# Two key branches as one run of steps, with the gate features computed bank by bank between the steps and silu built from an exponential and a reciprocal

## The chip, the cores and the metric

One core of one Trainium2 chip runs the whole program. The metric is the device time of one execution in microseconds (us). TensorE (PE) does the matmuls and its weight loads (PEld), VectorE (DVE) and ScalarE (ACT) the elementwise work, GpSimd (POOL) some of it, and SyncE (SP) issues the DMAs.

## The reference

The program is one step of a small decoder trunk: an mLSTM layer and then a native sparse attention layer, for 512 prompt rows and 32 sample rows (8 sequences of 4). The change lies in the attention layer. Cut to what matters:

```
p = rmsnorm(x) @ w_in                       # queries q, gate features z, head gates g
z = p[..., B_ATT:4*B_ATT].reshape(b, s, 3, B_ATT)      # one z for each of three branches
o_sel = softmax(q @ k_sel + mask) @ v_sel   # selected branch (here every block is selected)
o_win = softmax(q @ k_win + mask) @ v_win   # window branch
y = (o * g[..., None]).reshape(b, s, 3, B_ATT) * silu(z)
y = sum(y, axis=2) @ w_out                  # over the three branches
return x + rmsnorm(y, norm_post)
```

silu(z) is z / (1 + exp(-z)). There are 16 query heads of width 64 in 4 key groups. A prompt row attends to the prompt rows up to itself; a sample row attends to 512 cached rows and to the new rows of its own sequence.

## The kernel before

The attention layer runs as stages, each an `nc.Block()` of five instruction streams (one for each engine), with all engines joined at its end: `stage_query`, `stage_cmp_branch` (the compressed branch, br 0), `stage_key_branch` twice (br 1 the selected branch, br 2 the window branch), and `stage_out`.

`stage_key_branch` (L2005) begins with the branch's gate features. `z_features` (L1789) computes one weight chunk as 8 banks: for each of 4 feature tiles and two halves of the rows (256, and 256 + 32 sample rows) 16 matmul pairs into one PSUM bank. `z_silu` (L1804) takes each bank on ACT with Silu into `k.z`. Two chunks make a branch. Then `turn_samples` (L1837) and `add_samples` (L1849) add the sample rows of the branch before.

Then come the steps. A step n is a pair of heads (`pairs`, L2029) of one query tile i of 128 rows; four steps are a unit, and the 32 steps of a branch run over i = 0 to 3 with two units (gp = 0, 1) for each i. The scores of step n have 128(i+1) columns. In step n each engine does in this order:

- PE: the scores A(n) into two banks (L2083, with the causal mask added at L2087), the sample work that falls to this step, the transposes T(n-1) of the exponentials of the step before (L2150), and, at the third step of a unit, the row factors Rc and the values O of the unit before (L2159, L2170).
- DVE: the two maxima of A(n) (`maximum`, L2238), sample work, one of the two copies of T(n-1) out of PSUM (`keep`, L2061), and at some steps `weights` (L2249, L2251) and `out` (L2256, L2262; the latter multiplies by `k.z`).
- ACT: the two exponentials of A(n) (L2210), sample work, and the other copy of T(n-1) (L2059).

The sample work takes two sequences in 8 steps: keys turned at steps 0 and 1 (L2096, copied by DVE at L2279), scores at step 2 (L2106 to L2118), weights turned at step 3 (L2126), values at step 4 (L2138). Its rows come by DMA from the cache (L2187, L2189), issued on SP once the values of the two sequences before are there.

PSUM banks 0 to 5 go round: `open_bank` (L103) takes the next of `k.nring` = 6 banks and makes PE wait until whoever reads the bank has released the use six openings earlier (`bank_free`). Banks 6 and 7 belong to O and Rc. All waits are semaphores, and each engine runs its list strictly in order. `Steps.then` makes an engine wait for its own last instruction.

Of the kernel before, what the change touches and what calls it, by code (L numbers as in the profile page):

```python
# [8 lines left out]
ALU = mybir.AluOpType  # L9
# [1779 lines left out]
def z_features(pe, k, br, c):  # L1789

    w = chunk(pe, k, CH_IN + 3 + 2 * br + c)
    for hh in range(HPG):
        for hf, (t0, t1) in enumerate(HALF):
            b, full = open_bank(pe, k, ("z", br, HPG * c + hh, hf))
            for kt in range(KD):
                for par in range(2):
                    x = 256 * par + DH * hh
                    m = pe.matmul(b[64 * par:64 * par + 64, 0:t1 - t0], w[:, kt, x:x + DH], k.xnT[:, kt, t0:t1],  # L1798
                                  start=kt == 0, stop=kt == KD - 1)
            m.then_inc(full, 1)  # L1800
    k.chunk_last[CH_IN + 3 + 2 * br + c] = k.bank_of[("z", br, HPG * c + HPG - 1, 1)]


def z_silu(act, k, br, c):  # L1804
    for t in range(HPG * c, HPG * c + HPG):
        for hf in range(2):
            b, free = full_bank(act, k, ("z", br, t, hf))
            m = act.activation(k.z[:, t, 256 * hf:256 * hf + 256], b[:, 0:256], ACT.Silu)  # L1808
            if hf:
                m = act.activation(k.zs[:, br % 2, t, :], b[:, 256:288], ACT.Silu)  # L1810
            m.then_inc(free, 1)
# [193 lines left out]
def stage_key_branch(nc, k, ctx, br):  # L2005
# [3 lines left out]
    def sb(name, shape, dt=F32):  # L2009
        return ctx.enter_context(nc.sbuf_tensor(f"{name}_{br}", shape, dt))  # L2010
# [15 lines left out]
    raw = k.arena[:, (NT + 1) * D:(NT + 1) * D + 4096].rearrange("p (s r x) -> p s r x", s=2, r=4)  # L2026
    block = ctx.enter_context(nc.Block())
    units = [(i, gp) for i in range(NT) for gp in range(2)]
    pairs = [(i, gp, hh) for i, gp in units for hh in range(HPG)]  # L2029
    NP, NU = len(pairs), len(units)  # L2030
    EVERY = NP // NQ
    KEYS, SCORES, TURNS, VALUES = (0, 1), 2, 3, 4
    v = br - 1
    ADDED = NU * v

    def two(n, stage):


        return n // EVERY if n < NP and n % EVERY == stage else None

    def head(n, par):
        i, gp, hh = pairs[n]
        return 8 * gp + HPG * par + hh

    def unit_at(n, behind):

        n -= behind
        return n // HPG if 0 <= n < NP and n % HPG == HPG - 1 else None
    def keep(eng, n, par):
        i, gp, hh = pairs[n]  # L2050
        u = n // HPG
        if hh == 0 and u >= 2:
            bank, c = k.bank_of[("O", br, u - 2)]
            eng.wait_ge(k.bank_full[bank], c)
        b, free = full_bank(eng, k, ("T", br, n, par))
        dst = PT[:, u % 2, par, 0:i + 1, hh, :]
        src = b[:, 0:128 * (i + 1)].rearrange("p (j q) -> p j q", q=128)
        if par:
            eng.activation(dst, src, ACT.Copy).then_inc(free, 1)  # L2059
        else:  # L2060
            eng.tensor_copy(dst, src).then_inc(free, 1)  # L2061

    max_no = {}
    for n in range(NP):
        for par in range(2):
            max_no["A", n, par] = k.maxima + len(max_no) + 1
        if two(n, SCORES) is not None:
            max_no["sA", two(n, SCORES)] = k.maxima + len(max_no) + 1
# [3 lines left out]
    def _(pe):  # L2072
        z_features(pe, k, br, 0)
        z_features(pe, k, br, 1)
        turn_samples(pe, k, br - 1)
        for n in range(STEPS):
            if n < NP:
                i, gp, hh = pairs[n]
                w = 128 * (i + 1)
                banks = [open_bank(pe, k, ("A", br, n, par)) for par in range(2)]  # L2080
# [8 lines left out]
            for a in range(2):  # L2089
                q = two(n, KEYS[a])  # L2090
                if q is not None:
                    pe.wait_ge(k.raw_slot[a], 16 * k.raw_loads(br, 2 * q + a))
                    for gp in range(2):
                        b, full = open_bank(pe, k, ("sK", br, 2 * q + a, gp))
# [4 lines left out]
            if q is not None:  # L2099
                for a in range(2):  # L2100
                    for gp in range(2):
                        drained(pe, k, ("sK", br, 2 * q + a, gp))
                b, full = open_bank(pe, k, ("sA", br, q))
                for a in range(2):
                    for g in range(G):
                        m = pe.matmul(b[32 * g:32 * g + 32, :], k.QS[:, 2 * q + a, g, :], KTs[a][g // 2],  # L2106
                                      start=a == 0, stop=a == 1)
                if br == 2:

# [3 lines left out]
                b, full = open_bank(pe, k, ("sN", br, q))  # L2113
                for a in range(2):
                    for g in range(G):
                        pe.matmul(b[32 * g:32 * g + 32, 0:S], k.QS[:, 2 * q + a, g, :], k.KT[:, v, g // 2, T:TA],
                                  start=a == 0, stop=a == 1)
                pe.matmul(b[:, 0:S], k.identb[:, :], k.newb[:, S * q:S * q + S], start=False, stop=True,  # L2118
                          skip_group_check=True).then_inc(full, 1)
            s = two(n, TURNS)  # L2120
            if s is not None:
                drained(pe, k, ("sA", br, s))
                drained(pe, k, ("sN", br, s))
                b, full = open_bank(pe, k, ("sT", br, s))
# [3 lines left out]
                b, full = open_bank(pe, k, ("sTn", br, s))  # L2128
                pe.transpose(b[0:S, 0:128], sP[:, T:TA], k.ident[:, :]).then_inc(full, 1)
            s = two(n, VALUES)  # L2130
            if s is not None:
                drained(pe, k, ("sT", br, s))
                drained(pe, k, ("sTn", br, s))
                b, full = open_bank(pe, k, ("sO", br, s))
# [5 lines left out]
                for g in range(G):  # L2140
                    m = pe.matmul(both[32 * g:32 * g + 32], sPT[0:S, T + 32 * g:T + 32 * g + 32],
                                  k.V[0:S, v, NT, DH * g:DH * g + DH].unsqueeze(1).to_broadcast([S, 2, DH]), start=False, stop=True)
                m.then_inc(full, 1)
            if TURN <= n < NP + TURN:
                i, gp, hh = pairs[n - TURN]
                for par in range(2):
                    drained(pe, k, ("A", br, n - TURN, par))
                    b, full = open_bank(pe, k, ("T", br, n - TURN, par))
# [4 lines left out]
            if u is not None:  # L2153
                i, gp = units[u]
                pe.wait_ge(k.rc_ready, ADDED + u + 1)
                b, full = open_at(pe, k, ("Rc", br, u), 7)
# [6 lines left out]
                for hh in range(HPG):  # L2163
                    for par in range(2):
                        drained(pe, k, ("T", br, HPG * u + hh, par))
                b, full = open_at(pe, k, ("O", br, u), 6)
# [8 lines left out]
    def _(sp):  # L2175
        for s in range(SB):
            if s == 2:
                fetch_samples(sp, k, br - 1)
                load_chunks(sp, k, CH_IN + 3 + 2 * br + NW, CH_IN + 5 + 2 * br + NW)
            if s >= 2 and s % 2 == 0:  # L2180
                bank, n = k.bank_of[("sO", br, s // 2 - 1)]
                sp.wait_ge(k.bank_full[bank], n)
            if br == 1:
                for pg in range(4):
                    page = sp.value_load(k.pages[0:1, 4 * s + pg:4 * s + pg + 1], min_val=0, max_val=k.cache_kv.shape[0] - 1)
                    src = k.cache_kv[bass.ds(page, 1)].rearrange("o (t r) s g d -> (o t) r (s g d)", r=4)[:, :, 2 * SLOT:4 * SLOT]
                    sp.dma_start(raw[32 * pg:32 * pg + 32, s % 2, :, :], src).then_inc(k.raw_slot[s % 2], 16)  # L2187
            else:
                sp.dma_start(raw[:, s % 2, :, :], k.cache_win[s].rearrange("(t r) a g d -> t r (a g d)", r=4)).then_inc(k.raw_slot[s % 2], 16)  # L2189
        sp.wait_ge(k.os_back, 16 * SB * br)  # L2190
        for s in range(SB):
            drained(sp, k, ("sO", br, s // 2))
            sp.dma_start(k.scratch[s], k.osb[:, s, :]).then_inc(k.os_stored, 16)

    @block.scalar
    def _(act):
        z_silu(act, k, br, 0)
        z_silu(act, k, br, 1)
        for n in range(STEPS):
            if n < NP:  # L2200
                i, gp, hh = pairs[n]
                w = 128 * (i + 1)
                for par in range(2):
                    act.wait_ge(k.mx_ready, max_no["A", n, par])
                    b, free = full_bank(act, k, ("A", br, n, par))
                    if n >= 2:
                        bank, c = k.bank_of[("T", br, n - 2, par)]
# [4 lines left out]
            s = two(n, SCORES)  # L2212
            if s is not None:
                act.wait_ge(k.mx_ready, max_no["sA", s])
                if s:
                    bank, c = k.bank_of[("sTn", br, s - 1)]
                    act.wait_ge(k.bank_full[bank], c)
                if NQ * v + s:
                    act.wait_ge(k.ss_used, NQ * v + s)
                b, free = full_bank(act, k, ("sA", br, s))  # L2220
                act.activation(sP[:, 0:T], b[:, :], ACT.Exp, bias=snmx[:, 2:3], accum_out=ss[:, 0:1]).then_inc(free, 1)
                b, free = full_bank(act, k, ("sN", br, s))
                act.activation(sP[:, T:TA], b[:, 0:S], ACT.Exp, bias=snmx[:, 2:3], accum_out=ss[:, 1:2]).then_inc(free, 1)
            if TURN <= n < NP + TURN:
# [3 lines left out]
    def _(dve):  # L2228
        st = Steps(dve, k.dve_step, k, "dve")
        add_samples(dve, k, st, br - 1)  # L2230

        def maximum(n):
            i, gp, hh = pairs[n]
            for par in range(2):
                b, _ = full_bank(dve, k, ("A", br, n, par))
                if n >= 4:
                    drained(dve, k, ("A", br, n - 4, par))
                dve.tensor_reduce(out=nmx[:, n % 4, par:par + 1], in_=b[:, 0:128 * (i + 1)], axis=AX.X, op=ALU.max,  # L2238
                                  negate=True).then_inc(k.mx_ready, 1)

        def weights(u):
            i, gp = units[u]
            for hh in range(HPG):
                for par in range(2):
                    drained(dve, k, ("A", br, HPG * u + hh, par))
            if u >= 2:
                bank, c = k.bank_of[("Rc", br, u - 2)]
                dve.wait_ge(k.bank_full[bank], c)
            st.then(dve.reciprocal(rc[:, u % 2, :], sm[:, i, 8 * gp:8 * gp + 8]))  # L2249
            g0 = H * br + 8 * gp  # L2250
            dve.tensor_tensor(rc[:, u % 2, :], rc[:, u % 2, :], k.gt[:, i, g0:g0 + 8], ALU.mult).then_inc(k.rc_ready, 1)  # L2251

        def out(u):
            i, gp = units[u]
# [396 lines left out]
```

## Time and profile before

| | us |
|---|---|
| median of 3 runs | 1652.17 (1650.09 to 1654.25) |
| the profiled execution, its own time | 1647.33 |
| span of that execution, first to last instruction | 1645.4 |
| gate features and sample turn of branch 1 | 1200.40 to 1260.27 |
| steps of branch 1, to the first matmul of the next stage | 1260.27 to 1388.29 |
| gate features and sample turn of branch 2 | 1388.29 to 1448.16 |
| steps of branch 2, to the first matmul of `stage_out` | 1448.16 to 1570.96 |

The times in the lower part are microseconds from the start of the span. Over the span PE is busy for 90%, DVE for 36%, ACT for 25%. The work that the change touches lies between 1200.40 and 1570.96, 370.56 us.

### The profile page before, as it was taken

To read this page: it belongs to the slowest core of one execution; us is meant where nothing else is said; L and a number is where in the kernel's file an instruction comes from. 1 tells how busy PE (TensorE), PEld (TensorE's weight loads), DVE (VectorE), ACT (ScalarE), POOL (GpSimd) and SP (SyncE) were. 2 spreads that over 40 slices of the span, in tenths; PEclk is the share of its full clock that TensorE was granted. 3 is DMA by queue.
4 is the path that set the end of the run, shared out by engine and by line. 5 is a ranking of instruction groups with operands and counts; after the bars stand their busy time and mean duration, and the time that the engine had idled before them with its cause. 6 is when DMAs were issued, how large, how long until landed. Compare 5 with 4: busy or idle time off the path is not lost. (4 is left out here: it accounts for less than half of the span.)

```text
span 1645.4 us, 23383 instructions
## 1 busy us (share of the span) xinstructions
PE 1483.0 (90%) x9205; PEld 1009.7 (61%) x9205; DVE 597.6 (36%) x1234; ACT 413.5 (25%) x1022; POOL 171.2 (10%) x229
## 2 busy tenths in 40 slices
PE   6998499999996699997995999999999898989887
PEld 5887265565653698444443999787676454755433
DVE  1534325665756431006112331004212563056604
ACT  4111133242411421004102231221002342144402
POOL 4000140413020000000102210100000001000000
PEclk9999699999998799999997999988999899999999
DMA  5110025767677423114823332020322321233021
GB/s 172 52 51 0 15 107 188 249 215 239 221 257 257 153 103 117 54 56 153 285 104 109 98 105 76 6 81 23 110 76 84 102 57 57 52 104 109 3 71 55
DMA packets 92739, 181.96 MB, mean 111 GB/s; under 512 B 10024, under 2 KB 24004, under 8 KB 91428
## 3 DMA queue, kind: packets, MB, share of 16 engines
q1 hardware_dynamic: 89382, 163.76, 30.3%
q0 software_dynamic: 3248, 16.72, 3.1%
q8 instruction: 74, 1.21, 0.3%
q14 instruction: 35, 0.28, 0.1%
HBM read 133.82 MB, written 54.95 MB: 115 GB/s over the span
## 5 line engine op out<-in xcount | busy, mean ns | idle before, releaser
L1798 PE MATMUL ps<-xnT,wring 128*64 128x256 f32 (+1 forms) x1536 | 178.2, 395 | 4.4 <-PEq L2427 3.0
L1798 PEld LDWEIGHTS ps<-xnT,wring 128*64 128x64 f32 x1536 | 125.3, 138 | 57.2 <-issue 7.4
L1197 PE MATMUL ps<-wring,arena 128*128 128x512 f32 x320 | 140.3, 599 | 3.2 <-PEq L2427 3.2
L357 PE MATMUL ps<-xnT,wring 128*128 128x288 f32 (+1 forms) x512 | 120.5, 397 | 1.1 <-PEq L2573 1.1
L1197 PEld LDWEIGHTS ps<-wring,arena 128*128 128x128 f32 x320 | 61.0, 192 | 82.7 <-issue 82.7
L1197 PE MATMUL ps<-wring,xcT 128*128 128x512 f32 x256 | 110.9, 594 | 0.0
L357 PEld LDWEIGHTS ps<-xnT,wring 128*128 128x128 f32 x512 | 97.8, 192 | 20.8 <-ACT xnT L277 1.2
L952 DVE SCALAR_TENSOR_TENSOR wring<-wring,nbw,ps 128x512 f32<-128x512 f32 x128 | 87.0, 740 | 64.7 <-PE ps L662 64.6
L2210 ACT ACTIVATE P<-ps,nmx 128x128 f32<-128x128 f32 (+3 forms) x128 | 66.4, 524 | 101.0 <-DVE nmx L2238 100.8
L1197 PEld LDWEIGHTS ps<-wring,xcT 128*128 128x128 f32 x256 | 48.3, 190 | 62.7 <-issue 62.7
L1128 PE MATMUL ps<-xh,wh 128*128 128x256 f32 (+1 forms) x256 | 75.2, 294 | 11.0 <-DVE wl L1161 11.0
L2238 DVE TENSOR_REDUCE nmx<-ps 128x1 f32<-128x128 f32 (+3 forms) x128 | 56.7, 484 | 60.0 <-PE ps L2087 54.7
L1129 PE MATMUL ps<-xl,wh 128*128 128x256 f32 (+1 forms) x256 | 74.8, 292 | 0.0
L1130 PE MATMUL ps<-xh,wl 128*128 128x256 f32 (+1 forms) x256 | 74.4, 290 | 0.0
L2083 PE MATMUL ps<-KT,Qp 64*128 64x128 f32 (+3 forms) x256 | 53.1, 489 | 18.2 <-ACT P L2210 17.8
L744 PE MATMUL ps<-vt,kw 128*128 128x512 f32 x128 | 69.1, 630 | 0.0
L1553 PE MATMUL ps<-cRh,cwh 128*128 128x384 f32 x192 | 66.9, 348 | 0.0
L1555 PE MATMUL ps<-cRh,cwl 128*128 128x384 f32 x192 | 65.0, 339 | 0.0
L1554 PE MATMUL ps<-cRl,cwh 128*128 128x384 f32 x192 | 65.0, 338 | 0.0
L1808 ACT ACTIVATE z<-ps 128x256 f32<-128x256 f32 x48 | 18.4, 384 | 170.5 <-PE ps L1798 170.5
L1722 PE MATMUL ps<-xnT,wring 128*128 128x256 f32 (+1 forms) x256 | 58.9, 393 | 2.2 <-PEq L2619 2.2
L1128 PEld LDWEIGHTS ps<-xh,wh 128*128 128x128 f32 x256 | 49.2, 192 | 11.2 <-DVE wl L1161 11.2
(433 smaller groups left out, 2370.1 us busy)
## 6 DMA issues: line engine op xcount, KB each, us to landing
wring<-in_state_C_dram SPq DMA_DIRECT2D x32, 1024.0 KB, 6.2
out_dram<-wring SPq DMA_DIRECT2D x32, 1024.0 KB, 8.2
wring<-in_a_w_up_dram SPq DMA_DIRECT2D x8, 2048.0 KB, 9.0
wring<-in_b_w_in_dram SPq DMA_DIRECT2D x8, 2048.0 KB, 9.0
wring<-in_a_w_down_dram SPq DMA_DIRECT2D x4, 2048.0 KB, 8.1
craw<-in_cache_kv_dram SPq DMA_DIRECT2D x64, 128.0 KB
arena<-in_cache_kv_dram SPq DMA_DIRECT2D x32, 256.0 KB, 3.8
arena<-in_cache_win_dram SPq DMA_DIRECT2D x8, 1024.0 KB, 6.3
```

The lines of the kernel that those rows point to most:

```text
L357: m = pe.matmul(b[:, 0:t1 - t0], w[:, kt, 128 * m4:128 * m4 + 128], k.xnT[:, kt, t0:t1], start=kt == 0, stop=kt == KD - 1)
L744: m = pe.matmul(b[:, :], keys, vt[:, j, :], start=j == 0, stop=j == NT - 1)
L952: dve.scalar_tensor_tensor(out=c, in0=c, scalar=nbws[:, h % 2, 2 * S + s:2 * S + s + 1], in1=b[:, :], op0=ALU.mult, op1=ALU.add).then_inc( ...
L1128: pe.matmul(out, w_hi, x_hi, start=kt == 0, stop=False)
L1129: pe.matmul(out, w_hi, x_lo, start=False, stop=False)
L1130: m = pe.matmul(out, w_lo, x_hi, start=False, stop=kt == KD - 1)
L1197: m = pe.matmul(b[0:n, 0:w.shape[2]], xT[:, 8 * half + kt, 128 * i:128 * i + n], w[:, kt, :], start=half == 0 and kt == 0, stop=half == ha ...
L1553: pe.matmul(b[:, 0:CROW], w_hi, r_hi, start=j == 0, stop=False)
L1554: pe.matmul(b[:, 0:CROW], w_hi, r_lo, start=False, stop=False)
L1555: m = pe.matmul(b[:, 0:CROW], w_lo, r_hi, start=False, stop=j == 15)
L1798: m = pe.matmul(b[64 * par:64 * par + 64, 0:t1 - t0], w[:, kt, x:x + DH], k.xnT[:, kt, t0:t1], start=kt == 0, stop=kt == KD - 1)
L2210: act.activation(P[:, n % 2, par, 0:w], b[:, 0:w], ACT.Exp, bias=nmx[:, n % 4, par:par + 1], accum_out=sm[:, i, h:h + 1]).then_inc(free, 1)
```

## The change

- Both key branches become one stage, `stage_keys`, with 64 steps and no join between the branches. The units run over branch v, then gp, then i (before: i, then gp).
- Only the first of the four chunks of gate features, (br 1, c 0), is computed ahead of the steps, with Silu as before. The other three (24 banks) are computed one bank at a time in the even steps 0 to 46: `z_bank` stands on PE after A(n) and the sample work and ahead of T(n-1).
- For these 24 banks ACT computes exp(-z) into `zt`, which takes the place of three mask tensors that are no longer needed, and DVE (`gate`, after its copy of T(n-1)) adds 1 with a cap, takes the reciprocal, multiplies by the bank into `k.z` (and `k.zs`), and then releases the bank.
- The sample rows of the branch before are added at step 10 and step 46. SP fetches the first of them ahead of the first key rows, loads the later weight chunks at the sample rounds 1, 3, 5 and 7, and stores and fetches the rows of the first branch at round 4. POOL gates them ahead of unit 9.

```diff
+def z_bank(pe, k, br, c, n):
+    w = chunk(pe, k, CH_IN + 3 + 2 * br + c)
+    hh, hf = n % HPG, n // HPG
+    t0, t1 = HALF[hf]
+    b, full = open_bank(pe, k, ("z", br, HPG * c + hh, hf))
+    for kt in range(KD):
+        for par in range(2):
+            x = 256 * par + DH * hh
+            m = pe.matmul(b[64 * par:64 * par + 64, 0:t1 - t0], w[:, kt, x:x + DH], k.xnT[:, kt, t0:t1],
+                          start=kt == 0, stop=kt == KD - 1)
+    m.then_inc(full, 1)
-def stage_key_branch(nc, k, ctx, br):
+def stage_keys(nc, k, ctx):
-    units = [(i, gp) for i in range(NT) for gp in range(2)]
+    units = [(v, i, gp) for v in range(2) for gp in range(2) for i in range(NT)]
-    EVERY = NP // NQ
+    EVERY = NP // (2 * NQ)
+    ROWS_BACK = {10: 0, 46: 1}
+    GATED_AT = 9
+    def gates_at(n):
+        if n % 2 or n >= 3 * NP // 4:
+            return None
+        c, m = n // (2 * 2 * HPG) + 1, n // 2 % (2 * HPG)
+        return (1 + c // 2, c % 2, m), ...
     @block.tensor
-        z_features(pe, k, br, 0)
-        z_features(pe, k, br, 1)
-        turn_samples(pe, k, br - 1)
+        z_features(pe, k, 1, 0)
         for n in range(STEPS):
+            if n in ROWS_BACK:
+                turn_samples(pe, k, ROWS_BACK[n])
...
+            if gates_at(n) is not None:
+                z_bank(pe, k, *gates_at(n)[0])
             if TURN <= n < NP + TURN:
...
     @block.sync
+        fetch_samples(sp, k, 0)
+        for q in range(2 * NQ):
...
+            if q in (1, 3, 5, 7):
+                c = CH_IN + 5 + NW + q // 2
+                load_chunks(sp, k, c, c + 1)
+            if q == NQ:
+                store_rows(0)
+                bank, n = k.bank_of[("osT", 0)]
+                sp.wait_ge(k.bank_full[bank], n)
+                fetch_samples(sp, k, 1)
+        store_rows(1)
     @block.scalar
+            if gates_at(n) is not None:
+                (br, c, m), _ = gates_at(n)
+                if n:
+                    act.wait_ge(k.gate_done, n // 2)
+                b, _ = full_bank(act, k, ("z", br, HPG * c + m % HPG, m // HPG))
+                w = 256 + S * (m // HPG)
+                act.activation(zt[:, 0:w], b[:, 0:w], ACT.Exp, scale=-1.0).then_inc(k.gate_exp, 1)
             if TURN <= n < NP + TURN:
                 keep(act, n - TURN, 1)
     @block.vector
+        def gate(n):
+            (br, c, m), before = gates_at(n)
+            t, hf = HPG * c + m % HPG, m // HPG
+            w = 256 + S * hf
+            dve.wait_ge(k.gate_exp, n // 2 + 1)
+            st.then(dve.tensor_scalar(zt[:, 0:w], zt[:, 0:w], 1.0, 3.0e38, ALU.add, ALU.min))
+            st.then(dve.reciprocal(zt[:, 0:w], zt[:, 0:w]))
+            b, free = full_bank(dve, k, ("z", br, t, hf))
+            if hf:
+                st.then(dve.tensor_tensor(k.zs[:, br % 2, t, :], b[:, 256:w], zt[:, 256:w], ALU.mult))
+            st.then(dve.tensor_tensor(k.z[:, t, 256 * hf:256 * hf + 256], b[:, 0:256], zt[:, 0:256], ALU.mult))
+            dve.sem_inc(free, 1)
+            dve.sem_inc(k.gate_done, 1)
...
             if TURN <= n < NP + TURN:
                 keep(dve, n - TURN, 0)
+            if gates_at(n) is not None:
+                gate(n)
```

## Rows read from the trace of the kernel before

**Rows 1.** Windows: sum of stretches 1260.27:1388.29, 1448.16:1570.96; us, then busy us by engine

```profile
sum 250.82, PE 212.45 PEld 122.18 DVE 149.01 ACT 105.15 POOL 20.25; mean PE 106.22 PEld 61.09 DVE 74.50 ACT 52.57 POOL 10.12
```

**Rows 2.** Windows by i, then tail; us, busy us (instructions) by engine, PEclk, DMA, GB/s

```profile
1448.16:1466.16 18.00, 15.70 (x181) 9.89 (x178) 10.48 (x37) 9.04 (x39) 0.00 (x0) 1.00 0.79 202
1466.16:1491.37 25.21, 21.88 (x218) 12.79 (x217) 16.87 (x46) 11.04 (x44) 2.53 (x2) 1.00 0.30 110
1491.37:1522.43 31.06, 28.06 (x242) 16.43 (x241) 19.71 (x46) 13.68 (x45) 2.53 (x2) 0.95 0.22 75
1522.43:1555.47 33.04, 29.41 (x252) 16.18 (x252) 21.83 (x43) 16.09 (x44) 2.53 (x2) 1.00 0.01 3
1555.47:1570.96 15.49, 9.45 (x56) 5.03 (x55) 5.87 (x10) 2.54 (x6) 2.53 (x2) 0.89 0.00 0
...
1308.86:1338.62 29.76, 26.62 (x241) 15.13 (x240) 19.58 (x46) 13.67 (x45) 2.53 (x2) 1.00 0.29 84
1371.41:1388.29 16.88, 11.03 (x57) 5.31 (x55) 5.87 (x10) 2.75 (x7) 2.53 (x2) 0.80 0.00 0
```

**Rows 3.** PE's waits in the steps of branch 1, and its i = 1 window (as rows 2)

```profile
PE ps L2096 <- DMA arena<-in_cache_kv_dram: 4.8, 4, 3.5
...
1277.73:1308.86 31.13, 25.69 (x217) 15.31 (x216) 17.02 (x46) 11.21 (x44) 2.53 (x2) 0.84 0.29 88
```

**Rows 4.** Timeline of PE: gate features of branch 2; start us, us, instructions, idle before

```profile
1388.29 58.89 PE L1798 MATMUL ps<-xnT,wring 128*64 128x256 f32 x512 [3.04 <-PEq L2427]
```

**Rows 5.** Timeline of PE: Rc, O, A, T of i = 1 steps, next A

```profile
1487.34 1.09 PE L2159 MATMUL ps<-ident,rc 128*64 128x128 f32 x16
1488.27 1.89 PE L2170 MATMUL ps<-PT,V 128*64 128x512 f32 x8
1490.08 0.70 PE L2083 MATMUL ps<-KT,Qp 64*128 64x256 f32 x4
...
1490.84 0.61 PE L2150 MATMUL ps<-ident,P 128*128 128x128 f32 x4
1491.37 0.92 PE L2083 MATMUL ps<-KT,Qp 64*128 64x384 f32 x4
```

**Rows 6.** Groups by line and form: line, engine, op, count; busy us, mean ns; idle

```profile
L1808 ACT ACTIVATE z<-ps 128x256 f32<-128x256 f32 x48 | 18.4, 384 | 170.5 <-PE ps L1798 170.5
L453 DVE TENSOR_SCALAR convt<-arena,vecs 128x568 f32<-128x568 f32 x16 | 9.2, 574 | 55.8 <-ACT arena L426 55.8
L1861 DVE TENSOR_TENSOR bmask<-ps,zs 128x256 f32<-128x256 f32 x2 | 0.8, 425 | 95.1 <-PE ps L1844 95.1
```

**Rows 7.** The same view: reciprocals and tensor-scalars of 8 and 16 columns

```profile
L1983 DVE RECIPROCAL csm<-csm 128x16 f32<-128x16 f32 x4 | 1.0, 252 | 0.1
L1982 DVE TENSOR_SCALAR csm<-csm 128x16 f32<-128x16 f32 x4 | 0.7, 175 | 0.1
L1983 DVE RECIPROCAL csm<-csm 128x8 f32<-128x8 f32 x1 | 0.2, 202 | 0.0
L1982 DVE TENSOR_SCALAR csm<-csm 128x8 f32<-128x8 f32 x1 | 0.2, 172 | 0.0
```

**Rows 8.** Timeline of DVE: two dependent products of 256 columns

```profile
1448.27 0.42 DVE L1861 TENSOR_TENSOR bmask<-ps,zs 128x256 f32<-128x256 f32 x1 [62.22 <-PE ps L1844]
1448.84 0.42 DVE L1863 TENSOR_TENSOR arena<-arena,bmask 128x256 f32<-128x256 f32 x1
```

**Rows 9.** Groups by form in the steps of branch 2, width 256

```profile
L2210 ACT ACTIVATE P<-ps,nmx 128x256 f32<-128x256 f32 x16 | 7.4, 470 | 12.4 <-DVE nmx L2238 12.4
L2238 DVE TENSOR_REDUCE nmx<-ps 128x1 f32<-128x256 f32 x16 | 6.0, 418 | 6.3 <-PE ps L2087 5.4 <-DVE tmp L2262 0.6 <-ACT P L2210 0.3
L2061 DVE COPY PT<-ps 128x256 f32<-128x256 f32 x8 | 3.3, 413 | 0.2 <-DVE osb L2304 0.2
```

**Rows 10.** Timeline of SP: issues during the gate features of branch 1

```profile
1201.12 10.20 SPq L2187 DMA_DIRECT2D arena<-in_cache_kv_dram  x8
1211.36 2.90 SPq L1825 DMA_DIRECT2D osall<-sample_rows  x8
```

More of the change, by code:

```diff
@@ L1786, in _, with z_silu_bank @@
         dve.memset(k.QS[:, :, :, :], 0.0).then_inc(k.q_clear, 1)
-def z_features(pe, k, br, c):
[L1791 to L1801, printed above, removed]
-def z_silu(act, k, br, c):
[L1805 to L1811, printed above, removed]
+def z_bank(pe, k, br, c, n):
[9 more added lines that the diff above has]
+    m.then_inc(full, 1)
+    k.chunk_last[CH_IN + 3 + 2 * br + c] = k.bank_of[("z", br, HPG * c + hh, hf)]
+def z_features(pe, k, br, c):
+    for n in range(2 * HPG):
+        z_bank(pe, k, br, c, n)
+def z_silu_bank(act, k, br, c, n):
+    t, hf = HPG * c + n % HPG, n // HPG
+    b, free = full_bank(act, k, ("z", br, t, hf))
+    m = act.activation(k.z[:, t, 256 * hf:256 * hf + 256], b[:, 0:256], ACT.Silu)
+    if hf:
+        m = act.activation(k.zs[:, br % 2, t, :], b[:, 256:288], ACT.Silu)
+    m.then_inc(free, 1)
+def z_silu(act, k, br, c):
+    for n in range(2 * HPG):
+        z_silu_bank(act, k, br, c, n)
 def z_ready(eng, k, br, c):
@@ L2112, in _ @@
                 m.then_inc(full, 1)
-                b, full = open_bank(pe, k, ("sN", br, q))
+                b, full = open_bank(pe, k, ("sN", q))
                 for a in range(2):
                     for g in range(G):
-                        pe.matmul(b[32 * g:32 * g + 32, 0:S], k.QS[:, 2 * q + a, g, :], k.KT[:, v, g // 2, T:TA],
+                        pe.matmul(b[32 * g:32 * g + 32, 0:S], k.QS[:, 2 * (q % NQ) + a, g, :], k.KT[:, q // NQ, g // 2, T:TA],
                                   start=a == 0, stop=a == 1)
-                pe.matmul(b[:, 0:S], k.identb[:, :], k.newb[:, S * q:S * q + S], start=False, stop=True,
+                pe.matmul(b[:, 0:S], k.identb[:, :], k.newb[:, S * (q % NQ):S * (q % NQ) + S], start=False, stop=True,
                           skip_group_check=True).then_inc(full, 1)
[L2120 to L2124, printed above, removed]
+            q = two(n, TURNS)
+            if q is not None:
+                drained(pe, k, ("sA", q))
+                drained(pe, k, ("sN", q))
+                b, full = open_bank(pe, k, ("sT", q))
                 for r in range(4):
@@ L2127, in _ @@
                 m.then_inc(full, 1)
-                b, full = open_bank(pe, k, ("sTn", br, s))
+                b, full = open_bank(pe, k, ("sTn", q))
                 pe.transpose(b[0:S, 0:128], sP[:, T:TA], k.ident[:, :]).then_inc(full, 1)
[L2130 to L2134, printed above, removed]
+            q = two(n, VALUES)
+            if q is not None:
+                drained(pe, k, ("sT", q))
+                drained(pe, k, ("sTn", q))
+                b, full = open_bank(pe, k, ("sO", q))
                 both = b[:, 0:2 * DH].rearrange("p (a d) -> p a d", a=2)
@@ L2153, in _ @@
             if u is not None:
-                i, gp = units[u]
-                pe.wait_ge(k.rc_ready, ADDED + u + 1)
-                b, full = open_at(pe, k, ("Rc", br, u), 7)
+                v, i, gp = units[u]
+                pe.wait_ge(k.rc_ready, u + 1)
+                b, full = open_at(pe, k, ("Rc", u), 7)
                 for hh in range(HPG):
@@ L2281, in _ @@
-            if s is not None:
-                if s:
-                    drained(dve, k, ("sN", br, s - 1))
-                b, _ = full_bank(dve, k, ("sA", br, s))
+            q = two(n, SCORES)
+            if q is not None:
+                if q:
+                    drained(dve, k, ("sN", q - 1))
+                b, _ = full_bank(dve, k, ("sA", q))
                 dve.tensor_reduce(out=snmx[:, 0:1], in_=b[:, :], axis=AX.X, op=ALU.max)
-                b, _ = full_bank(dve, k, ("sN", br, s))
+                b, _ = full_bank(dve, k, ("sN", q))
@@ L2287, in _ @@
                 st.then(dve.tensor_reduce(out=snmx[:, 1:2], in_=b[:, 0:S], axis=AX.X, op=ALU.max))
                 dve.tensor_reduce(out=snmx[:, 2:3], in_=snmx[:, 0:2], axis=AX.X, op=ALU.max, negate=True).then_inc(k.mx_ready, 1)
-            s = two(n, TURNS)
-            if s is not None:
-                if s:
-                    bank, c = k.bank_of[("sO", br, s - 1)]
+            q = two(n, TURNS)
+            if q is not None:
+                if q:
+                    bank, c = k.bank_of[("sO", q - 1)]
@@ L2301, in _ @@
+            if q is not None:
+                drained(dve, k, ("sN", q))
                 st.then(dve.tensor_tensor(ss[:, 2:3], ss[:, 0:1], ss[:, 1:2], ALU.add))
                 st.then(dve.reciprocal(ss[:, 2:3], ss[:, 2:3]))
-                b, free = full_bank(dve, k, ("sO", br, s))
-                st.then(dve.tensor_scalar(k.osb[:, 2 * s:2 * s + 2, :], b[:, 0:2 * DH].rearrange("p (a d) -> p a d", a=2),
+                if q % NQ == 0:
+                    dve.wait_ge(k.os_stored, 16 * SB * (q // NQ + 1))
+                b, free = full_bank(dve, k, ("sO", q))
+                s = 2 * (q % NQ)
+                st.then(dve.tensor_scalar(k.osb[:, s:s + 2, :], b[:, 0:2 * DH].rearrange("p (a d) -> p a d", a=2),
@@ L2425, in stage_attention @@
             stage_cmp_branch(nc, k, c)
-        for br in (1, 2):
-            with ExitStack() as c:
-                stage_key_branch(nc, k, c, br)
+        with ExitStack() as c:
+            stage_keys(nc, k, c)
     with ExitStack() as c:
```

168 lines of the change are left out of this document (82 added, 86 removed).

## The prediction

> **What bounds the kernel now.** I read the page's table of busy time first: PE is busy for 90% of the span, so either PE's work or its waits set the time. The windows come next, cut at the first matmul of each part. The change touches 370.56 us. Of these 250.82 are the steps of the two branches, with the tail after each, and in them PE is busy for 212.45 [rows 1]; the other 119.7 are the gate features and two short turns of sample rows, where PE never waits (16 banks in 58.89 us, 3.68 each [rows 4]).
>
> Busy is not the same as work, because in some stretches the granted clock was the lower level, 1.2 GHz instead of 2.4, and the same instructions took longer. The i = 1 window of branch 1 has a granted clock of 0.84 and PE busy for 25.69 where the same window of branch 2, at 1.00, has 21.88: 3.8 us. The i = 2 window of branch 2 (0.95) has 28.06 where branch 1 (1.00) has 26.62: 1.4 us. The tails (0.80 and 0.89) hold the last A, two T, Rc and O of i = 3. By the i = 1 steps, Rc takes 0.93 and O 0.9 for each key tile, A 0.76 and T 0.53 for two tiles [rows 5], so a tail is about 8 us of work at the full clock (an estimate), against 11.03 and 9.45 busy: 3.0 and 1.5 us [rows 2, 3]. Work is thus 212.45 - 9.7, about 202 us, and the steps lose 250.8 - 202 = 48.8 us to waits and to the lower clock. That is what the change can win. The largest pieces are the two tails (16.88 - 8 and 15.49 - 8, 16.4 us) and the wait for the first round of cache rows in branch 1 (4.8 us, with the lower clock behind it).
>
> **The change part by part.**
>
> *The matmuls.* None is added or removed. Three chunks of gate features, 24 banks x 3.68 = 88.3 us [rows 4], move from two blocks without waits into the steps, where PE does wait. If they covered every wait of steps 0 to 47 there would remain the 16 steps without them and the last tail. Half of the non-tail loss of branch 2 is (2.30 + 3.33 + 3.00 + 3.63 + 1.4)/2 = 6.8, and the tail 7.5 [rows 2]: 14.3 lost instead of 48.8, a gain of 34 us. That is the ceiling.
>
> *What is removed.* The first branch's tail goes: its 8 us of work join the stream, its 8.9 us of loss vanish. The wait for cache rows goes as well: between the values of one round and the keys of the next there are now two gate banks, 7.4 us more, against a longest wait of 3.5 [rows 3]. The Silu of 48 banks becomes an Exp for 24 of them; ACT's 0.38 us a bank [rows 6] I take as the same for Exp, between 0.3 and 0.5, the span of this row and the 256-column exponential of the steps (0.47 [rows 9]). It lies beside PE's transposes and is not last.
>
> *What DVE gets.* This is the price. For each bank DVE runs three or four dependent instructions: tensor_scalar with two operations, 574 ns for 568 columns [rows 6], so about 0.30 for 256; a reciprocal; a product of 0.425 [rows 6]; and between dependent ones 1448.84 - 1448.27 - 0.42 = 0.15 [rows 8]. No reciprocal of this width is in the trace. Its bounds: from 8 to 16 columns a reciprocal grows from 202 to 252 ns, 6.25 ns a column, while a tensor_scalar on the same data grows from 172 to 175 [rows 7]. Carried on, 256 columns take 0.252 + 240 x 0.00625 = 1.75 us, and 288 take 1.95. The lower bound is the maximum's 418 ns [rows 9], if width costs nothing special; the upper 2.3, if the growth has not yet reached its final slope. I take 1.75, since the only rows of this operation carry that slope. A gate is then 0.30 + 0.15 + 1.75 + 0.15 + 0.42 + 0.2 to the release = 3.0 us, and 3.5 for a bank with sample rows, which adds a product and 32 columns.
>
> The Trainium skill speaks against the change here: "VectorE: DVE Perf Modes", section "First, the fixed hardware budget", says that the reciprocal is an iterative divide with a repeat count of 8. By that rule the slope would be steeper than these rows show; they agree that it is not the rate of a copy.
>
> *Who waits for the gate.* DVE reaches it after its copy of T(n-1), which PE makes only after the bank. With t = 0 at the bank's last matmul and i = 1: half of T about 0.27, the way 0.2, the copy 0.41 [rows 5, 9], so the gate begins at 0.88 and ends at 3.85, or 4.4 with sample rows. Queued behind it on DVE stands the maximum of A(n+1), and behind that on ACT its exponential. On PE the sixth opening after the bank needs this very bank. In steps n = 0 and 4 of each 8 that is the second key bank or the second bank of T(n) in step n+1, and PE is there after T(n-1), A(n+1) and half of the next group, 0.53 + 0.76 + 0.27 = 1.5. It waits 2.35 to 2.9, and after a longer T(n-1) copy a little more: 2.75 in the mean. In n = 2 and 6 of each 8 PE has Rc and O first, 2.74 for i = 1 [rows 5], so it comes at about 4.3 and finds the gate done. There the exponential of A(n+1) is last, for about 0.5 (maximum 0.42 and exponential 0.47 against one A of 0.76 [rows 5, 9]). In 16 steps four of each: 4 x 2.75 + 4 x 0.5 = 13 us.
>
> *The sum.* Three times 13 = 39, the 16 steps without banks 6.8, the last tail 7.5: 53.3 lost, against 48.8 now: +4.5 us. To this comes the clock. It fell behind the 3.5 us wait, in both tails, and in one i = 2 window [rows 2, 3]. Twelve waits of 2.75 are new. I take four drops at 1 us each, since that one cost 31.06 - 29.76 = 1.3 with some wait in it [rows 2]; none to twelve is the range, 0 to 12 us. Together +8.5 us.
>
> *The rest at nothing.* SP issues the fetch of sample rows (2.90 us) ahead of the first key rows (10.20 us [rows 10]). These have 29 us of gate features as cover, so both are issued at about 14 us; without the cover it would cost 2.9. The weight chunks are issued one round or more before their use, and POOL's gating and the sample turns have whole units of slack. Uncovered, a sample turn would cost the 1.1 us that stands in the 119.7.
>
> The profiled execution takes 1647.33 us, so the sum gives 1655.8 for it. It lies 4.8 below the median of 1652.17, and against the median I predict 1661.
>
> **The rivals.**
>
> *A, faster: the wide reciprocal runs at the rate of the other DVE operations* (about 0.45 us). For it: no row has more than 16 columns. Against it: the slope [rows 7]. A gate is 1.3 to 1.5 shorter and the heavy waits 1.35: 3 x (4 x 1.35 + 4 x 0.3) = 20, +14.3 = 34 lost, -14.5 us, no drops of the clock: 1638. Since each microsecond of the gate counts 4 x 3 = 12 times, it decides from a gate 0.7 us shorter than mine.
>
> *B, no change: the gaps inside the gate are hidden*, so that durations alone count (2.5 and 2.9). For it: DVE runs on within 0.1 after small operations by the idle column [rows 7]; against it the 0.15 after 256 columns [rows 8]. -0.55 x 12 = -6.6: -2 us, and fewer drops: 1650.
>
> *C, slower still: each column takes eight passes* of the 1.04 ns that a column of the other operations takes (418 ns for 256 with the start [rows 9]), 8.3 ns. The gate is 0.55 longer: +6.6 on the forecast, 1668. This is the rule of the skill's section named above; the 6.25 of this trace speaks against it, though the slope might still grow with width.
>
> *D: the banks cover nothing because a transfer comes late*, a weight chunk or key rows behind the stores of round 4. One such wait cost 4.8 + 3.8 of lower clock [rows 3]: 1670. The order on SP speaks against it.
>
> **How the numbers follow.** Forecast 0.40, A 0.20, B 0.20, C 0.15, D 0.05. A measurement of this kernel tells about 0.3%, 5 us, from no change. Faster by more: A 0.20, B 0.06, the forecast's low end 0.02, 0.28. Within: B 0.11, forecast 0.10, 0.21. Slower: the rest, 0.51. The range goes from A's value less a little, 1636, to C with eight more drops of the clock and D, 1680.
>
> **What would show it.** In the profile after: reciprocals of 256 columns with a mean near 1.75 us (step right), 0.45 (A) or 2.2 (C); DVE busy higher by 24 x 2.6 = 62 us; PE's waits in the steps led by "DVE" releasing a bank to the second key bank and to the second bank of T, some twelve of about 2.75 us; the weight loads and matmuls unchanged in count; no wait for cache rows; one tail of about 15 us. The prediction is wrong if the gate's end lies under PE's other work, or if DVE's own order delays the gate's start beyond 0.9 us.

## The result and the profile after

The changed kernel takes 1674.34 us (1670.1 to 1676.39, 4 runs), the kernel before, run beside it, 1653.21: a ratio of 1.0125, 95% interval 1.0097 to 1.0153. It is slower, by 21 us; the prediction was 1661 with a range of 1636 to 1680. The profiled execution of after takes 1675.55 us against 1647.33 for before. One execution further down, of the kernel with the join alone, took 3810.15 us, over twice as long as its other five, and is left out of that kernel's time.

The page's table of busy time, per engine: busy us, share of the span, instructions. DVE has 661.5; before it had 36% of a span of 1645.4.

```profile
PE 1506.4 (90%) x9205; PEld 1001.0 (60%) x9205; DVE 661.5 (40%) x1318; ACT 411.6 (25%) x1008; POOL 171.3 (10%) x229
```

The window of before that holds the whole changed stretch, from the first gate feature to the first matmul of `stage_out` (columns as in [rows 2]: length, then PE's busy time):

```profile
1200.40:1570.96 370.56, 332.19 (x2964) 212.62 (x2965) 149.01 (x355) 119.91 (x403) 24.03 (x18) 0.97 0.24 71
```

The same stretch of after, then by parts: the gate features ahead of the steps, steps 0 to 15, 16 to 31, 32 to 47, and the rest with the tail.

```profile
1201.46:1599.38 397.92, 354.80 (x2965) 204.03 (x2965) 212.52 (x439) 118.06 (x389) 24.11 (x18) 0.92 0.22 67
1201.46:1230.95 29.49, 29.49 (x257) 22.11 (x257) 0.00 (x0) 2.95 (x10) 1.89 (x1) 1.00 0.25 77
1230.95:1326.64 95.69, 84.52 (x719) 47.46 (x717) 53.70 (x109) 28.60 (x94) 2.54 (x2) 0.91 0.21 67
1326.64:1425.65 99.01, 89.20 (x725) 49.48 (x724) 58.05 (x117) 29.28 (x97) 5.09 (x4) 0.91 0.21 69
1425.65:1527.71 102.06, 92.11 (x759) 50.78 (x758) 58.99 (x119) 29.28 (x97) 6.98 (x5) 0.90 0.21 63
1527.71:1599.38 71.67, 59.48 (x512) 34.20 (x511) 41.79 (x97) 27.94 (x94) 7.60 (x6) 0.95 0.25 64
```

The stretch grows by 397.92 - 370.56 = 27.4 us, all but 0.9 of what the two profiled executions differ by. PE's idle time in it grows by 43.1 - 38.4 = 4.7. Its busy time grows by 22.6, for the same matmuls (2964 and 2965 records). So most of the loss is not waiting: the granted clock, 0.97 before, is 0.92. It is 0.91, 0.91 and 0.90 in the three parts with banks, 1.00 ahead of them.

PE's waits in this stretch of after: who waits for whom, us in total, times, longest.

```profile
PE ps L2104 <- ACT P L2242: 13.6, 18, 2.0
PE ps L2172 <- DVEq L2290: 12.0, 7, 1.8
PE ps L2117 <- DVEq L2290: 8.8, 5, 1.8
PE ps L1197 <- PEq L2485: 3.2, 1, 3.2
PE ps L2181 <- DVE rc L2303: 2.1, 1, 2.1
PE ps L2149 <- DVEq L2290: 1.7, 1, 1.7
```

L2290 is the gate's release of its bank. Seven banks of T (L2172), five second key banks (L2117) and one bank of sample weights (L2149) wait for it, 13 waits of 1.7 us in the mean, 22.5 us together. No wait for cache rows is left, where before had 4.8 us [rows 3], and one tail of 15.5 us stands where there were two. The exponentials (L2242, 13.6 + 0.7 + 0.3 = 14.6 us) were waited for before, too; the steps of its two branches show, for A alone:

```profile
PE ps L2083 <- ACT P L2210: 7.6, 9, 2.1
PE ps L2083 <- ACT P L2210: 10.2, 11, 2.1
```

So 22.5 us of new waits stand in place of others that went, and idle time grows by only 4.7.

The gate's instructions, groups by line and form as in [rows 6]:

```profile
L2285 DVE RECIPROCAL masks<-masks 128x288 f32<-128x288 f32 x12 | 23.4, 1953 | 0.4
L2285 DVE RECIPROCAL masks<-masks 128x256 f32<-128x256 f32 x12 | 21.0, 1752 | 0.4
L2289 DVE TENSOR_TENSOR z<-ps,masks 128x256 f32<-128x256 f32 x24 | 10.2, 424 | 0.8
L2284 DVE TENSOR_SCALAR masks<-masks 128x288 f32<-128x288 f32 x12 | 3.6, 300 | 0.0
L2288 DVE TENSOR_TENSOR zs<-ps,masks 128x32 f32<-128x32 f32 x12 | 2.3, 191 | 0.4
```

One period from the timeline, around the bank of step 32 (start us, us, instructions, idle before and its releaser):

```profile
1427.64 3.67 PE L1798 MATMUL ps<-xnT,wring 128*64 128x256 f32 x32
1431.24 1.09 PE L2172 MATMUL ps<-ident,P 128*128 128x128 f32 x8
1431.94 0.69 DVE L2082 COPY PT<-ps 128x512 f32<-128x512 f32 x1 [1.73 <-PE ps L2172]
1432.27 0.49 PE L2104 MATMUL ps<-KT,Qp 64*128 64x128 f32 x4
1432.54 0.28 DVE L2284 TENSOR_SCALAR masks<-masks 128x256 f32<-128x256 f32 x1
1432.81 0.60 PE L2117 MATMUL ps<-ident,arena 128*128 128x128 f32 x4
1432.86 1.75 DVE L2285 RECIPROCAL masks<-masks 128x256 f32<-128x256 f32 x1
1434.65 0.42 DVE L2289 TENSOR_TENSOR z<-ps,masks 128x256 f32<-128x256 f32 x1
1435.19 0.65 PE L2117 MATMUL ps<-ident,arena 128*128 128x128 f32 x4 [1.77 <-DVEq L2290]
1435.39 0.49 DVE L2275 TENSOR_REDUCE nmx<-ps 128x1 f32<-128x128 f32 x2 [0.32 <-DVE z L2289]
1436.67 0.80 PE L2104 MATMUL ps<-KT,Qp 64*128 64x128 f32 x4 [0.61 <-ACT P L2242]
```

PE has T, A and half of a key group to do and then stands for 1.77 us, until the gate is through. Behind it come the maximum of A(n+1), its exponential, and a second wait of 0.61. The same time in windows of 4 us shows what follows (the clock is the third number from the end):

```profile
1428.00:1432.00 4.00, 4.00 (x39) 2.68 (x36) 1.96 (x6) 1.19 (x5) 1.27 (x1) 1.00 0.00 0
1432.00:1436.00 4.00, 2.23 (x20) 1.53 (x17) 3.61 (x7) 0.88 (x3) 0.00 (x0) 1.00 0.00 0
1436.00:1440.00 4.00, 3.39 (x19) 1.26 (x22) 2.03 (x7) 1.50 (x9) 0.00 (x0) 0.52 0.01 4
1440.00:1444.00 4.00, 4.00 (x42) 1.83 (x36) 0.94 (x3) 1.05 (x4) 0.00 (x0) 0.63 0.01 2
1444.00:1448.00 4.00, 4.00 (x42) 2.52 (x40) 1.58 (x3) 0.58 (x2) 0.00 (x0) 1.00 0.00 0
```

Behind the two waits the clock is at its lower level, 1.2 GHz, for most of two windows, in which PE has hardly a wait. With the whole stretch cut in this way, into windows of 2 us, the clock falls 13 times in after and 4 times in before, and the time at the lower level adds up to 61 us against 24. Half of such time is lost, as an estimate: about 31 us against 12 (29 against 10 if only PE's busy time in it is counted), and that is 19 of the 22.6 us; where the other 3.6 went stays open. Eleven of the 13 falls stand right behind a wait for the gate (two such waits have none); of the other two, one is behind a wait of 2.0 us for an exponential and one in the tail. In five places, as here, a second wait of 0.6 to 0.9 us follows the first, and the fall costs 3.4 us; at the other six it costs 1.7, though one of them has a second wait too (1.0 us).

### The profile page after: what moved, and what is told of

The parts are those of the page before. It is cut to its first block and busy times, and to the rows that moved or that the text cites. A ratio compares the mean times of both kernels' runs of the same rounds, so it can differ in the third digit from the quotient of the medians.

```text
span 1673.8 us, 23648 instructions
## 1 busy us (share of the span) xinstructions
PE 1506.4 (90%) x9205; PEld 1001.0 (60%) x9205; DVE 661.5 (40%) x1318; ACT 411.6 (25%) x1008; POOL 171.3 (10%) x229
## 5 line engine op out<-in xcount | busy, mean ns | idle before, releaser
L1798 PE MATMUL ps<-xnT,wring 128*64 128x256 f32 (+1 forms) x1536 | 191.8, 409 | 1.3 <-PEq L2483 1.3
L1798 PEld LDWEIGHTS ps<-xnT,wring 128*64 128x64 f32 x1536 | 117.1, 143 | 67.7 <-issue 11.2
L2242 ACT ACTIVATE P<-ps,nmx 128x128 f32<-128x128 f32 (+3 forms) x128 | 66.4, 523 | 153.4 <-DVE nmx L2275 153.4
L2104 PE MATMUL ps<-KT,Qp 64*128 64x128 f32 (+3 forms) x256 | 56.0, 514 | 13.7 <-ACT P L2242 13.6
L2172 PE MATMUL ps<-ident,P 128*128 128x128 f32 x320 | 50.1, 283 | 12.8 <-DVEq L2290 12.0
L2082 DVE COPY PT<-ps 128x128 f32<-128x128 f32 (+3 forms) x64 | 30.9, 483 | 75.1 <-PE ps L2172 74.4
```

Source lines behind the costliest of these rows:

```text
L2242: act.activation(P[:, n % 2, par, 0:w], b[:, 0:w], ACT.Exp, bias=nmx[:, n % 4, par:par + 1], accum_out=sm[:, i, h:h + 1]).then_inc(free, 1)
```

## Experiments

Theory: the gate on DVE holds PE up in every heavy step (the banks of n = 0 and 4 of each 8), mostly by its reciprocal, and each such wait also puts the clock down; the waits cost some 20 us and the clock about as much again. Rivals: the join itself costs the time (order of work, weight chunks, DMA); DVE is simply too busy; or only the late release of the PSUM bank counts. All ratios are against the kernel before, on the same chip (1654.62 us beside the first four kernels, 1652.47 beside the last three). In the profiled executions the stretch begins between 1200.40 and 1209.71 us, after the same work in all of them, so stretches are compared with stretches and times with times.

### Without the reciprocal

This kernel leaves out the inverse, so the bank is multiplied by 1 + exp(-z) and the result is another one; all other work stays.

```diff
-            st.then(dve.reciprocal(zt[:, 0:w], zt[:, 0:w]))
```

> The changed kernel without the reciprocal on DVE (the gate factor then is 1 + exp(-z) instead of its inverse, so this part of the computation is changed). The gate is shorter by 1.75 to 1.95 us, 24 times. Theory (gate and clock): the thirteen PE waits that end with the gate's release, 22.5 us together, all but go, and with them most of the stretches at 1.2 GHz that made PE's same instructions busy for 22.6 us longer: 1674 - 40 = 1634 us, 1626 to 1645. Rival (join): the loss comes from interleaving the banks and joining the branches, whatever the gate: 1674 less a few us, 1665 to 1674. Rival (waits only, clock not tied to them): 1674 - 20 = 1654.

Measured: 1629.38 us (1628.92 to 1635.13), ratio 0.9857 (0.9815 to 0.9899). The 24 reciprocals take 44.4 us of DVE, and the kernel takes 45 us longer with them (1674.34 - 1629.38). The window of the stretch:

```profile
1203.17:1553.22 350.05, 329.31 (x2965) 196.56 (x2965) 167.62 (x415) 118.18 (x389) 24.13 (x18) 0.99 0.25 76
```

PE's largest wait in it:

```profile
PE ps L2104 <- ACT P L2242: 13.8, 18, 2.0
```

The waits for the gate are gone to the last one, the wait for the exponentials is as in after (13.8 and 13.6), and the clock is 0.99. Idle falls from 43.1 to 20.7 (the waits: 22.4 us), busy from 354.80 to 329.31 (the clock: 25.5 us). So one instruction on an engine that is 40% busy carries more than the whole loss, and the rival by which only the waits go and the clock stays (1654) falls. Through which wait it acts, and whether the clock is a cost of its own, is for the next two kernels.

### The bank released early

ACT copies the bank to where the result goes and releases it; DVE multiplies in place. The gate is as long as before, but no bank hangs on it.

```diff
             act.activation(zt[:, 0:w], b[:, 0:w], ACT.Exp, scale=-1.0).then_inc(k.gate_exp, 1)
+            x = act.activation(k.z[:, t, 256*hf:256*hf+256], b[:, 0:256], ACT.Copy)
+            if hf:
+                x = act.activation(k.zs[:, br % 2, t, :], b[:, 256:w], ACT.Copy)
+            x.then_inc(free, 1)
...
-            b, free = full_bank(dve, k, ("z", br, t, hf))
+            drained(dve, k, ("z", br, t, hf))
...
-            dve.sem_inc(free, 1)
```

> ACT copies the bank's raw gate features into z after its exponential and releases the bank itself; DVE's gate stays where it is in DVE's list and multiplies in place. The bank is free about 1 us after PE has filled it instead of 4 us. Theory (DVE's order): the maximum of step n+1 still stands behind the gate, and its exponential then is what PE waits for at A(n+2) or at the next bank; the waits change their name and stay, 1669 to 1679 us. Rival (bank): only the held bank makes PE wait; the 22.5 us go and the clock with them, 1630 to 1645 us.

Measured: 1662.6 us (1659.15 to 1674.98, 10 runs), ratio 1.0053 (1.0028 to 1.0078). It lies between the two expected ranges, so both expectations missed. The window of the stretch, of the profiled execution (1671.92 us; lines stand up to six lower in these kernels than in after):

```profile
1204.67:1595.75 391.08, 346.75 (x2964) 203.56 (x2965) 212.23 (x439) 124.59 (x425) 24.10 (x18) 0.94 0.22 68
```

PE's waits for the exponentials:

```profile
PE ps L2104 <- ACT P L2242: 26.7, 19, 2.7
PE ps L1798 <- ACT P L2242: 9.0, 5, 1.9
PE ps L1853 <- ACT P L2242: 2.2, 1, 2.2
```

And from the timeline the wait at the place that was shown for after:

```profile
1434.65 0.49 PE L2104 MATMUL ps<-KT,Qp 64*128 64x128 f32 x4 [2.49 <-ACT P L2242]
```

No wait for the gate's release is left, and yet PE is idle for 44.3 us, against 43.1 in after. 26.7 + 9.0 + 2.2 = 37.9 us stand under the exponential, where after had 14.6 under it and 22.5 under the gate. PE passes the gate's bank and stops at the next A, for a bank that the exponential of the step has not read, and the maximum for that exponential stands behind the gate in DVE's list. So PE waited for the same gate in two ways, by its bank and by the exponential behind it, and the rival that only the bank counts falls. What did change is the clock: its mean over the whole execution is 0.946 to 0.951 in the eight that took 1659 to 1665 us, 0.941 in the other two (1671.92, which the profile shows, and 1674.98), and 0.939 to 0.944 in after. Only one of the slower two was profiled, so whether the other eight have the same waits, and why their clock is higher, stays open.

### Work laid into the waits

Each heavy wait gets 16 repeated transposes ahead of it, whose results are those that the bank would hold anyway: at the key banks and at T. Nothing else is changed; DVE's work and order are those of after.

```diff
+                        fill = 16 if a and not gp and gates_at(n - 1) is not None else 0
-                        for r in range(4):
+                        for r in [x % 4 for x in range(fill + 4)]:
...
+                    fill = 16 // (i + 1) if n % EVERY == 5 and not par and gates_at(n - 1) is not None else 0
-                    for j in range(i + 1):
+                    for j in [x % (i + 1) for x in range((fill + 1) * (i + 1))]:
```

> The changed kernel with 16 transposes repeated into a bank that PE already has open, just ahead of each of the 12 openings that wait longest for the gate: 12 x 16 x 0.11 us = 21 us of work added at 2.4 GHz, nothing taken away. Theory (gate and clock): the repeats fill waits of about 1.8 us, PE no longer idles there, and the clock stays at 2.4 GHz behind them: the time falls although work was added, 1648 to 1664 us, and the mean granted clock of the stage rises from 0.92 to 0.96 or more. Rival (clock costs nothing, DVE's chain sets the pace): 1672 to 1680 us with a clock that rises, or as now.

Measured: 1654.53 us (1651.66 to 1656.98, 10 runs), ratio 0.9999 (0.9981 to 1.0017): 20 us faster than after, with work added. The window of the stretch (lines stand one or two lower than in after, so L2150 is the bank of sample weights):

```profile
1203.47:1576.86 373.39, 350.09 (x3157) 216.21 (x3157) 212.06 (x439) 117.78 (x389) 24.09 (x18) 1.00 0.24 71
```

PE's waits for ACT and for the gate:

```profile
PE ps L2104 <- ACT P L2244: 14.3, 19, 2.0
PE ps L2150 <- DVEq L2292: 1.7, 1, 1.7
```

And the two groups that hold the added transposes:

```profile
L2174 PE MATMUL ps<-ident,P 128*128 128x128 f32 x416 | 59.2, 277 | 1.0 <-ACT P L2244 0.7
L2118 PE MATMUL ps<-ident,arena 128*128 128x128 f32 x224 | 28.8, 275 | 0.4
```

There are 192 matmuls more, 96 in each group: 96 x 59.2/416 + 96 x 28.8/224 = 26 us. Idle falls by 43.1 - 23.3 = 19.8, so the filler costs 6 us more than the waits that it fills. PE's busy time should then grow by 26, and it falls by 4.7: some 31 us come back with the clock, which rounds to 1.00 over the whole stretch. The sum of both, 6 - 31 = -25, is what the stretch shows (397.92 to 373.39). Not all of it is kept: `stage_out`, right behind it, takes 77.54 us at a clock of 0.90, and 74.42 at 0.94 in after. So the clock is a cost of its own: the gate ends no sooner, the waits for it were only filled.

### The join alone

The three chunks stay blocks with Silu, within the single run of steps, ahead of steps 16, 32 and 48.

```diff
+    BLOCKS = {16: (1, 1), 32: (2, 0), 48: (2, 1)}
     def gates_at(n):
+        return None
...
+            if n in BLOCKS:
+                z_features(pe, k, *BLOCKS[n])     # ACT: z_silu(act, k, *BLOCKS[n])
```

> The join alone: one run of 64 steps as in the changed kernel, but each chunk of gate features as one block of eight banks ahead of steps 16, 32 and 48, with Silu on ACT and no gate on DVE. Theory: the tail of the first branch goes (8.9 us of loss), each block costs a change of the activation table and back beside PE's 29 us, about 1 us: 1653 - 6 = 1647 us, 1641 to 1652. Rival (join): the join or the order of units itself is what makes the changed kernel slower: 1660 us or more.

Measured: 1641.86 us (1634.21 to 1644.14, 5 runs), ratio 0.9906 (0.9875 to 0.9937). The window of the stretch:

```profile
1207.68:1567.98 360.30, 330.47 (x2964) 201.38 (x2965) 149.49 (x355) 125.28 (x407) 24.07 (x18) 0.97 0.25 73
```

Two of PE's waits in it (lines stand two lower than in after):

```profile
PE ps L2106 <- ACT P L2246: 15.1, 24, 2.0
PE ps L2119 <- DMA arena<-in_cache_kv_dram: 6.4, 4, 2.6
```

The join is worth 12.8 us (1654.62 - 1641.86), where the prediction gave 8.9 to the first tail's loss; so the join is not what costs, and idle falls from 38.4 to 29.8. The stretch is 10.3 us shorter (370.56 to 360.30). The wait for cache rows is back with 6.4 us. It is absent in every kernel that has the banks in the steps, so it is the banks that cover it, as predicted.

### The same gate without a reciprocal

silu(z) = z (1 + tanh(z/2))/2, so ACT can give tanh in place of exp, and DVE needs two instructions instead of three.

```diff
-            act.activation(zt[:, 0:w], b[:, 0:w], ACT.Exp, scale=-1.0).then_inc(k.gate_exp, 1)
+            act.activation(zt[:, 0:w], b[:, 0:w], ACT.Tanh, scale=0.5).then_inc(k.gate_exp, 1)
...
-            st.then(dve.tensor_scalar(zt[:, 0:w], zt[:, 0:w], 1.0, 3.0e38, ALU.add, ALU.min))
-            st.then(dve.reciprocal(zt[:, 0:w], zt[:, 0:w]))
+            st.then(dve.tensor_scalar(zt[:, 0:w], zt[:, 0:w], 0.5, 0.5, ALU.mult, ALU.add))
```

> The changed kernel with silu from tanh: ACT computes tanh(z/2) where it computed exp(-z), DVE makes 0.5 tanh + 0.5 of it with one tensor_scalar and multiplies by the bank; no reciprocal, the full result. DVE's gate has the two or three instructions of e1_no_reciprocal. Theory (gate and clock): as e1_no_reciprocal, 1625 to 1640 us. Rival (tables): tanh and exp need a change of ACT's activation table, 48 times 1.28 us between the steps, on the path of the exponentials: 1660 us or more, with table loads in the trace.

Measured: 1628.9 us (1626.52 to 1630.05), ratio 0.986 (0.984 to 0.9879). It is faster than both kernels, by 24 us than before and by 45 than after. The window of the stretch:

```profile
1200.48:1550.35 349.87, 329.19 (x2965) 196.69 (x2965) 167.63 (x415) 117.97 (x389) 24.11 (x18) 0.99 0.26 76
```

And, from the groups, the only load of a table in the steps:

```profile
L2242 ACT ACT_TABLE_LOAD x1 | 1.3, 1283 | 0.2 <-PE ps L2108 0.2
```

The stretch is e1's to 0.2 us. The 24 tanh stand between the 128 exponentials of the steps, and there is one load of 1.28 us ahead of them all, not one at each change. The Trainium skill, "ScalarE: Activation LUTs", section "Table sets: the hidden batching unit", lists tanh in the set of exp; this trace agrees.

### The gate one step later on DVE

As the early release, and DVE runs `gate(n - 1)` at the end of step n, so behind the maximum that had stood behind it.

```diff
-            if gates_at(n) is not None:
-                gate(n)
+            if n and gates_at(n - 1) is not None:
+                gate(n - 1)
```

> As e2_early_release, but DVE runs the gate of step n one step later, behind its maximum and its copy of step n+1, with the reciprocal kept: the same work on every engine as e2_early_release, in another order on DVE. Theory (DVE's order): the waits for ACT's exponentials, 37.9 us in e2_early_release, fall to the 14 us that e1_no_reciprocal has, and the clock with them: 1628 to 1645 us. Rival (DVE load): the 62 us of gates that DVE works more are what costs, wherever they stand: 1655 to 1665 us.

Measured: 1639.62 us (1634.54 to 1645.56), ratio 0.9912 (0.9887 to 0.9937), with all 24 reciprocals in place. The window of the stretch:

```profile
1209.71:1569.43 359.72, 332.19 (x2964) 196.76 (x2965) 212.89 (x439) 122.21 (x425) 24.07 (x18) 0.98 0.25 74
```

PE's waits for the exponentials:

```profile
PE ps L2104 <- ACT P L2242: 16.7, 22, 4.7
PE ps L2172 <- ACT P L2242: 4.5, 6, 1.1
```

And from the timeline a reciprocal with PE's work beside it:

```profile
1255.62 1.75 DVE L2290 RECIPROCAL masks<-masks 128x256 f32<-128x256 f32 x1
...
1255.95 1.08 PE L2158 MATMUL ps<-arena 128*32 128x128 f32 x32
...
1257.31 1.95 PE L1798 MATMUL ps<-xnT,wring 128*64 128x256 f32 x16
```

DVE is as busy as in after (212.89 and 212.52), and 35 us are gone (1674.34 - 1639.62). So the load on DVE is not the cause; the place in its list is. Against the early release alone (1662.6) the later place is worth 23 us. The waits for the gate are gone, and those for the exponentials are 21.2 us, not 37.9. Even so the reciprocal is not free at the later place: the kernel stays 11 us behind the one with tanh (1628.9). At the longest wait, 4.7 us, the gate of the last bank and then `out` stand ahead of a maximum that PE's next A hangs on.

### Both

The late gate with tanh.

> e6_late_gate with tanh in place of exponential and reciprocal: short gate, early release and the later place together. Theory: the waits that the short gate leaves are not the gate's any more, so nothing is added to the gain: within 5 us of e5_tanh, 1622 to 1640 us. Rival (each part counts by itself): 8 us or more under e5_tanh.

Measured: 1628.11 us (1625.5 to 1633.34), ratio 0.986 (0.9832 to 0.9889). It lies within the range of tanh alone (1626.52 to 1630.05). With a gate of about 1 us, neither its place nor the early release changes the time.

## Why the prediction was right, and which term was not

The sign, the place and the mechanism held, and the time lies within the range, 13 us above the forecast. Of the sum, one term was far too small (the clock) and another too large by almost half (the waits for the gate), and the second hid part of the first. A slip stands ahead of both: 212.45 - 9.7 is 202.75, not 202, so 48.1 us were lost before, not 48.8, and by its own rows the forecast should have been 0.7 higher.

- **The reciprocal.** 1.75 and 1.95 us were carried on from 8 and 16 columns [rows 7]; 1752 and 1953 ns were measured. Rival A falls, and with it the gain that it would have brought. Rival C, eight passes a column, falls too: (1953 - 1752)/32 is 6.28 ns a column. The Trainium skill's repeat count of 8 ("VectorE: DVE Perf Modes", section "First, the fixed hardware budget"), read as 8.3 ns a column (an estimate; the page gives no time), does not hold as a price here; the slope of two small rows did.
- **Exp for Silu.** Taken as 0.38 us; the 24 exponentials of after take 384 ns at 256 columns and 411 at 288.
- **DVE's load.** 62 us more were predicted, 661.5 - 597.6 = 63.9 came.
- **Where PE waits.** Named were the second key bank and the second bank of T, some twelve times; they were five and seven, and one more.
- **How long.** 2.75 us were predicted, 1.7 measured: 33 us against 22.5. Two steps of the working failed. The timeline shows 0.04 us between tensor_scalar, reciprocal and product, not the 0.15 of [rows 8]; so the gate took 2.65 us from its start to PE's release, not 3.0, and 3.1 with sample rows, not 3.5. This is rival B's mechanism, which was right on the gaps. And PE came later: 2.1 us after the end of the bank here (1431.31 to 1433.41), 1.4 to 2.5 and 2.0 in the mean of the twelve, not 1.5, since T(n-1), A(n+1) and the first key bank have other widths than those of i = 1. The gate's start, predicted at 0.88, was 0.8 in the mean, but 1.2 here (1431.31 to 1432.54); that is beyond the 0.9 named as a sign of being wrong, and it was T of i = 3 and its copy, not DVE's other work, that put it there.
- **What was removed.** The first tail and the wait for cache rows went, the other tail stayed with 15.5 us (1583.84 to 1599.38). No wait of PE in the stretch is put down to a transfer. Rival D falls.
- **The clock.** This is the mis-sized term. The prediction put four new drops at 1 us, 4 us. There were eleven behind the gate's waits, with 54 us at the lower level, half of it lost (an estimate), so 2.5 us each, 27 us. The 1 us was taken from the one i = 2 window of [rows 2]; the dearer drops, 3.8 us in the i = 1 window of branch 1 [rows 2, 3] and 3.0 in its tail, stood in the same part and were not used. And the count of four was chosen, not argued: its bound ("none to twelve") had the right number, at too low a price.

The sum again, with what was measured: the 51 us of idle time that the prediction's 53.3 hold (2.2 of them are clock) were 43.1, 8 less; the 2.2 + 4 = 6.2 us of lower clock were about 31, 25 more. With 17 more, the forecast's +8.5 becomes 25.5, of the 27.4 us that the stretch grew by. The ceiling of 34 us that the prediction gave the change was not far off: tanh, with the same banks in the same places, wins 24.

## What to carry to other kernels

An instruction of 1.75 us on an engine that is 40% busy can cost its full length on the bound engine (here 44.4 us of reciprocals cost 45 us, waits and lower clock together) if the next step's first instruction stands behind it in the same list: put it behind that instruction, or find a form without it (here tanh for exp and reciprocal). On TensorE count such a wait twice, once for its length and once for the lower clock that came behind it in 11 of 13 cases here, and price the drop by the row whose waits are most like it. Early release of a buffer brought 12 us of these 45, and took none of PE's idle time away in the execution profiled, while another result of the same engine was due right behind.

## What had not been expected of the hardware

- Behind 11 of the 13 waits of 1.6 to 1.8 us for the gate the granted clock fell to its lower level, and the loss there, about 27 us, is more than the waits themselves, 22.5. Filling the same waits with 26 us of work that nobody needs made the kernel 20 us faster.
- A reciprocal of 256 columns takes four times a product of the same width (1752 and 424 ns), and its growth from 256 to 288 columns, 6.28 ns each, is nearly the 6.25 from 8 to 16 [rows 7]: two narrow rows priced the wide one to 0.2%.
